# Loading the mixers' first rows, weights and constants during the projections, in a sparse-attention, retention and gated-delta step

## The chip, the cores and the metric

The kernel is one program on one core of a Trainium2 chip. The metric is the device time of one execution in microseconds (us). TensorE (PE) multiplies matrices, VectorE (DVE), ScalarE (ACT) and GpSimd (POOL) work on the tiles, and SyncE (SP) issues most of the transfers. SP, ACT and POOL each run their own list of instructions in order, so an instruction that waits for a semaphore holds everything behind it on that engine.

## What is computed

Two layers run on 2048 prompt tokens and on 8 sequences of 4 sample tokens each, whose past keys and values lie in a paged cache. The first layer has sparse attention (an index score picks 256 keys for each query) beside retention; the second is a gated delta rule. Only the first layer is touched here:

```python
def reference(x_prompt, x_sample, cache_k, cache_v, cache_kidx, ...):
    qa, ka, va, iq, ik, iw, za, qb, kb, vb, zb = ab_project(rmsnorm(yp, norm_w[layer]), pos_p, w_in_ab[j])
    oa = dsa_prompt(qa, ka, va, iq, ik, iw, topk_p)
    ob, r_new = retention_chunked(qb, kb, vb, zeros)
    yp = yp + ab_output(oa, za, ob, zb, gn_ret[j], w_out_ab[j])
    ...                     # the same for the samples, with dsa_sample over the pages
```

`ab_project` multiplies the normed rows by `w_in_ab` (1024 x 3140). The first 1092 columns are q, k, v and the index parts of the attention (part A), the other 2048 are the gates and the retention's q, k, v (part B).

## The kernel before

The program is a chain of stages. Each stage is a block of its own: at its end all engines meet, all semaphores are set back (L4106 to L4109), and the next stage begins. Two stages matter here.

**`layer0_project`** (L142) makes part A for 17 tiles of 128 rows (16 of the prompt, one of the samples). Per tile t: SP loads x (`rows`, L197); ACT squares and sums the row (`norm`, L237), POOL makes 1/rms (`rstd`, L323 and L324), ACT scales; PE transposes the tile (`turn`, L284), DVE multiplies by the norm weights on the way out of PSUM into `hT` (L277), PE multiplies by `w_all` in three cuts of 512, 512 and 68 columns (`project`, L293), ACT copies the result into `pr_out` (`evacuate`, L249), and SP stores `hT` and `pr_out` to DRAM (L224, L204). `w_all` is loaded once, in 8 transfers for each cut (L216). Beside this, the stage copies the samples' cache pages into DRAM tables, 128 pages of each kind: SP the index keys (L176), ACT the values (L192), POOL the keys (L185), eight pages per tile and engine. PE's order is turn(0), then for each t: turn(t + 1), project(t). POOL's order is, for each t: rstd(t), eight key pages. SP ends the stage by waiting for all stores and all pages (L227 to L233).

**`layer0_mixers`** (L501) makes part B from the stored `hT` and does the attention and the retention. Its order is written by hand: `mixers_order` (L342) gives every step a place (a number), and each engine runs its steps sorted by place; tile n's steps lie around 100 n. The steps named here are: `load` (L1418: part A's rows into `pra`, the rope tables, and with tile 0 nine constants, L1434), `load_h` (L1436: a tile of `hT`, into `hT_ahead` or `vst`), `load_w` (L1443: one block of part B's weights, 2 x 128 rows by 512 columns, 512 KB, into one of four places of `wb`), `project` (L747: four matmul records on one block; sixteen blocks for each tile of 128 rows; block u waits for its `load_w`, and `load_w` of block u waits until block u - 4 is used), `keep_b` (L917: PSUM to `prb`), `s_load` (L1453: nine small loads for the samples' index scores), `s_stage` (L1463: index pages), the samples' search for their 256th score on DVE (`s_bounds`, `s_count`, `s_rank`, L1163 to L1192), `s_store` (L1470: the samples' mask in 16 stores of 8 partitions x 2052), and `store_yb` (L1493: the retention's gated result, which waits for POOL's `gn_gate`, L1342).

The stage's first steps on SP, by place, are the loads of tile 0 (-460 for `load_h`, -413 for the first `load_w`, -401 for `load`). `store_yb` of tile f stands at 100 (f - 3) + 42, and the four `s_store` at 60, 70, 80 and 90, so that `load_w` steps stand between and behind them. The first mixers tiles (n below 0) are called the fill here: in them no attention scores run yet, and PE works mainly through part B's blocks.

Of the kernel before, what the change touches and what calls it, by code (L numbers as in the profile page):

```python
# [23 lines left out]
P = 128  # L24
D = 1024
KD = D // P
# [82 lines left out]
def after(n):  # L109

    return n + START
# [30 lines left out]
def layer0_project(nc, io, S):  # L142
# [3 lines left out]
    with ctx:  # L146
# [7 lines left out]
        pr = sb("pr_out", [P, 2, AW])  # L154
        ident = sb("ident0", [P, P])
        nw0 = sb("nw0", [P, KD])
        ssum, rstd, nhalf = sb("ssum0", [P, 2]), sb("rstd0", [P, 2]), sb("nhalf0", [P, 1])
        ptab = sb("ptab0", [1, DB * NPG], I32)
# [3 lines left out]
        block = ctx.enter_context(nc.Block())  # L162

# [31 lines left out]
        @block.sync  # L195
        def _(sp):
            def rows(t):  # L197
                if t >= 3:
                    sp.wait_ge(S["xT_ps"], after(2 * (t - 2)))
                sp.dma_start(x[:, t % 3, :], io["x_all"][t * P:(t + 1) * P, :]).then_inc(S["x0_loaded%d" % (t % 3)], 16)  # L200

            def store(t):
                sp.wait_ge(S["m_evac"], after(NA * (t + 1)))
                sp.dma_start(io["pr_all"][t * P:(t + 1) * P, 0:AW], pr[:, t % 2, :]).then_inc(S["pr_stored%d" % (t % 2)], 16)  # L204

            rows(0)
            rows(1)
            sp.dma_start(ptab[:, :], io["page_table"]).then_inc(S["ptab0_loaded"], 16)
            sp.dma_start(ident[:, :], io["ident"]).then_inc(S["c0_loaded"], 16)
            sp.dma_start(nw0[:, :], io["norm_w"][0:1, :].rearrange("a (c p) -> p (a c)", p=P),  # L210
                         allow_slow_non_contiguous=True).then_inc(S["c0_loaded"], 16)
            for n, (a, b) in enumerate(A_CUTS):
                if n == 2:
                    rows(2)
                for c in range(KD):
                    sp.dma_start(w_all[:, c, a:b], io["w_in_ab"][c * P:(c + 1) * P, a:b]).then_inc(S["w0_loaded%d" % n], 16)  # L216
            sp.wait_ge(S["ptab0_loaded"], after(16))
            for t in range(NT + 1):
                if 3 <= t + 2 <= NT:
                    rows(t + 2)  # L220
                if t < len(eighths):
                    index_pages(sp, *eighths[t])
                sp.wait_ge(S["hT_sb"], after(2 * t + 2))
                sp.dma_start(io["hT_all"][t * P:(t + 1) * P, :], hT[:, t % 3, :, :].rearrange("p c t -> p (c t)"))\  # L224
                  .then_inc(S["hT_stored%d" % (t % 3)], 16)
                store(t)
            sp.wait_ge(S["idx_kept"], after(16 * DB * NPG))  # L227
            sp.wait_ge(S["late_values"], 16 * DB * NPG)
            sp.wait_ge(S["value_kept"], after(16 * DB * NPG))
            for k in range(2):  # L230
                sp.wait_ge(S["pr_stored%d" % k], after(16 * len(range(k, NT + 1, 2))))
            for k in range(3):
                sp.wait_ge(S["hT_stored%d" % k], after(16 * len(range(k, NT + 1, 3))))  # L233

        @block.scalar
        def _(act):
# [12 lines left out]
            def evacuate(t):  # L249
                act.wait_ge(S["pr_stored%d" % (t % 2)], after(16 * (t // 2)))  # L250
                for n, (a, b) in enumerate(A_CUTS):
                    u = NA * t + n
                    act.wait_ge(S["m_ps"], after(u + 1))
                    act.copy(pr[:, t % 2, a:b], PA[u % 6][:, 0:b - a]).then_inc(S["m_evac"], 1)

            act.wait_ge(S["c0_loaded"], after(32))
# [26 lines left out]
        def _(pe):  # L283
# [9 lines left out]
            def project(t):  # L293
                pe.wait_ge(S["hT_sb"], after(2 * t + 2))
                for n, (a, b) in enumerate(A_CUTS):
# [12 lines left out]
            for t in range(NT + 1):  # L308
                if t + 1 <= NT:
                    turn(t + 1)  # L310
                project(t)

        @block.gpsimd
        def _(pool):
# [4 lines left out]
            for t in range(NT + 1):  # L319
# [6 lines left out]
                if t < len(eighths):  # L326
                    key_pages(pool, *eighths[t])
# [14 lines left out]
def mixers_order():  # L342
# [6 lines left out]
    for n in range(-4, NT):  # L349
        b = 100.0 * n  # L350
        f = n + 3
        if 0 <= f < NT:
            add(b - (83 if f else 101), "sp", "load", f)
# [23 lines left out]
            add(b + 42, "sp", "store_yb", f)  # L377
# [9 lines left out]
        if g <= NT:  # L387
            add(b - (60 if g <= TWO_H else 5), "sp", "load_h", g)
# [55 lines left out]
def sample_steps(add):  # L444
# [21 lines left out]
    for i in range(HB):  # L466
        add(60 + 10 * i, "sp", "s_store", i)
# [33 lines left out]
def layer0_mixers(nc, io, S):  # L501
    ctx = ExitStack()
    with ctx:
# [3 lines left out]
        pra, prb = sb("pra", [P, AW]), sb("prb", [P, ABW - AW])  # L507
        hT, wb = sb("hT_ahead", [P, KD, P]), sb("wb", [P, 4, 2, CH])
# [7 lines left out]
        ident, cmask = sb("ident", [P, P]), sb("cmask_t", [P, P])  # L516
        rmask = sb("rmask_t", [P, RH * P])
        qdec, kdec, cdec2 = sb("qdec_t", [P, 4 * P]), sb("kdec_t", [P, RH]), sb("cdec2_t", [P, 2])
        pow2, kside = sb("pow2_t", [P, STEPS + 1]), sb("kside_t", [P, NT])
        ropea, ropeb = sb("ropea_t", [P, 2, NHEADS17, 16]), sb("ropeb_t", [P, 2, HD])  # L520
        gng = sb("gng", [P, RH * RV])
# [91 lines left out]
        def _(pe):  # L613
            def turn_q(f):
                pe.wait_ge(S["roped"], nth("rope", f))
                if f == 0:
                    pe.wait_ge(S["c_loaded"], after(16 * 9))
# [69 lines left out]
            def s_turn():  # L687
                pe.wait_ge(S["s_roped"], after(1))
                pe.wait_ge(S["c_loaded"], after(16 * 9))
# [58 lines left out]
            def project(g, n, q):  # L748
                u = unit("project", g, n, q)
                if (n, q) == (0, 0):  # L750
                    pe.wait_ge(S["h_loaded"], after(16 * (g + 1)))
                if q == 0 and u:
                    pe.wait_ge(S["b_kept"], after(max(u // 4 - 1, 0) if g < FILL else u // 4))
                pe.wait_ge(S["w_loaded%d" % (u % 4)], after(16 * (u // 4 + 1)))
# [104 lines left out]
        def _(act):  # L859
# [57 lines left out]
            def keep_b(g, n):  # L917
                a, b = B_CUTS[B_TURN[n]]
# [52 lines left out]
            act.wait_ge(S["c_loaded"], after(16 * 9))  # L971
# [35 lines left out]
        def _(dve):  # L1007
# [228 lines left out]
            dve.wait_ge(S["c_loaded"], after(16 * 9))  # L1236
# [45 lines left out]
        def _(pool):  # L1282
            link, fresh = link_in(pool, S["pool_link"])

            def rope(f):
                pool.wait_ge(S["a_loaded"], after(48 * (f + 1)))
# [103 lines left out]
            pool.wait_ge(S["c_loaded"], after(16 * 9))  # L1390
# [26 lines left out]
        def _(sp):  # L1417
            def load(f):  # L1418
                rows = slice(f * P, (f + 1) * P)
                if f:  # L1420
                    sp.wait_ge(S["kv_stored"], after(48 * f))
                    sp.wait_ge(S["values_kept"], nth("values", f - 1))
                    sp.wait_ge(S["k_turned"], nth("turn_k", f - 1))
# [5 lines left out]
                if f == 0:  # L1429
                    for dst, src in ((ident[:, :], io["ident"]), (rmask[:, :], io["rmask"]),  # L1430
                                     (qdec[:, :], io["qdec4"]), (kdec[:, :], io["kdec"]),
                                     (cdec2[:, :], io["cdec2"]), (pow2[:, :], io["pow2"]), (cmask[:, :], io["cmask"]),
                                     (kside[:, :], io["kside"]), (gng[:, :], io["gn_ret"].partition_broadcast(P))):
                        sp.dma_start(dst, src, allow_slow_non_contiguous=True).then_inc(S["c_loaded"], 16)  # L1434

            def load_h(g):  # L1436
                if g:
                    last = g - 1 if g > TWO_H else g - 2
                    if last >= 0:
                        sp.wait_ge(S["projected"], nth("project", last, 3, 3))  # L1440
# [3 lines left out]
            def load_w(g, n, q):  # L1444
                u = unit("load_w", g, n, q)
                a, b = B_CUTS[B_TURN[n]]
                if u >= 4:
                    sp.wait_ge(S["projected"], after(u - 3))
# [128 lines left out]
    ptab0_loaded rstd0_ready ss0_ready value_kept w0_loaded0 w0_loaded1 w0_loaded2 x0_loaded0 x0_loaded1 x0_loaded2 x0_scaled xT_ps"""  # L1577
LAYER0_SIGNALS = """
    a_gated a_loaded a_out b_copied b_kept b_turned bounded c_loaded causal_ready counted exp_done
# [33 lines left out]
LINKS = "act_link dve_link pool_link late_values"  # L1613
# [2479 lines left out]
def hybrid_step(nc, io):  # L4093
    ctx = ExitStack()
    with ctx:
# [37 lines left out]
        layer0_project(nc, io, signals(PROJECT_SIGNALS))  # L4133
        layer0_mixers(nc, io, signals(LAYER0_SIGNALS))
# [67 lines left out]
```

## Time and profile before

| | us |
|---|---|
| median of 3 runs (lowest, highest) | 3490.69 (3488.24, 3498.69) |
| the profiled execution | 3500.4 |
| its span, first to last instruction | 3498.8 |
| PE busy in the span | 3158.2 (90%) |
| DVE, ACT, POOL busy | 1832.4, 1366.4, 899.4 |
| mean granted TensorE clock | 0.954 |

A line of the timeline has the start, the duration, the engine, the source line, the operation with what it writes and reads, how many records it merges, and in brackets the idle time of the engine before it with what ended it. Lines with SPq, ACTq or POOLq are of the engine's sequencer: the issue of a transfer, not the transfer. A line of the waits has who waited for what, the sum, how often, and the longest. A line of the transfers has the issues, KB each, and the median from the start of the issue to landing. TensorE records of 128x512 take 0.44 us each at its full level (2.4 GHz) when nothing holds it.

### The profile page before, as it was taken

What the parts mean: (1) busy time and instruction counts of PE and PEld (TensorE: products, weight loads), DVE (VectorE), ACT (ScalarE), POOL (GpSimd) and SP (SyncE); (2) the same over time, 40 slices, a digit from 0 to 9 for tenths busy, and PEclk for the clock granted to TensorE, in tenths of its full rate; (3) what the DMA queues carried; (4) which work ended last, traced back from release to release, by engine and by line L of the source; (5) the groups of instructions that cost most, each with busy time, mean ns of one, the idle gap of its engine ahead of it and who ended that gap; (6) DMA issues with size and microseconds to landing.
All of it is one profiled execution on the core that took longest, in us unless ns stands there. A gap on an engine that the chain in (4) does not pass through costs nothing. (4 is left out here: it accounts for less than half of the span.)

```text
span 3498.8 us, 46915 instructions
## 1 busy us (share of the span) xinstructions
PE 3158.2 (90%) x15557; PEld 1727.9 (49%) x15557; DVE 1832.4 (52%) x3700; ACT 1366.4 (39%) x2789; POOL 899.4 (26%) x1776
## 2 busy tenths in 40 slices
PE   7998888989998989978777999999999969898998
PEld 3553443444444444444444444444444446666664
DVE  0000395768887888884231441531522757667663
ACT  1220113666666767677422111121121334434442
POOL 3331133232222212100000000000000367765771
PEclk9999989999999999999978999999999989998999
DMA  5565666654443333310167111021111242234211
GB/s 184 172 189 194 220 213 198 199 159 151 150 146 124 121 113 101 118 47 29 36 234 279 40 57 69 27 67 55 30 61 34 65 157 75 103 97 130 94 61 67
DMA packets 260748, 408.21 MB, mean 117 GB/s; under 512 B 48024, under 2 KB 131393, under 8 KB 259233
## 3 DMA queue, kind: packets, MB, share of 16 engines
q1 hardware_dynamic: 237988, 388.50, 34.3%
q0 software_dynamic: 4096, 8.40, 1.0%
q10 hardware_dynamic: 18432, 8.40, 0.9%
q8 instruction: 125, 2.05, 0.2%
q14 instruction: 107, 0.88, 0.1%
HBM read 324.31 MB, written 103.82 MB: 122 GB/s over the span
## 5 line engine op out<-in xcount | busy, mean ns | idle before, releaser
L2522 PE MATMUL QB<-hT,w_c 128*128 128x512 f32 x1024 | 452.2, 596 | 0.0
L756 PE MATMUL PB<-wb,hT_ahead 128*128 128x512 f32 x832 | 420.5, 632 | 26.9 <-DMA wb<-in_w_in_ab 22.9
L2522 PEld LDWEIGHTS QB<-hT,w_c 128*128 128x128 f32 x1024 | 191.2, 191 | 219.5 <-issue 219.5
L302 PE MATMUL P0A<-w_all,hT 128*128 128x512 f32 (+1 forms) x816 | 267.2, 487 | 0.0
L945 ACT COPY ptT<-PT 128x512 f32<-128x512 f32 (+3 forms) x320 | 164.0, 519 | 250.6 <-PE PT L767 250.3
L2373 PE MATMUL QA<-arena,hT 128*128 128x512 f32 (+1 forms) x768 | 254.0, 486 | 6.7 <-DMA arena<-in_w_in_c 3.1
L3574 PE MATMUL RPJ<-w_co,oT 128*128 128x512 f32 x544 | 248.8, 607 | 4.2 <-ACT oT L3742 3.2
L756 PEld LDWEIGHTS PB<-wb,hT_ahead 128*128 128x128 f32 x832 | 150.4, 200 | 187.5 <-issue 160.0
L903 ACT ACTIVATE signs_out<-isc,mid 128x512 bf16<-128x512 f32 (+6 forms) x168 | 229.5, 1366 | 28.2 <-DVE mid L1046 27.1
L1060 DVE TENSOR_SCALAR_CACHE_REDUCE band<-isc,mid 128x384 bf16<-128x384 f32 (+6 forms) x168 | 236.4, 1407 | 1.3
L3152 POOL TENSOR_SCALAR stat<-stat 128x1 f32<-128x1 f32 x16 | 3.1, 192 | 817.9 <-POOLq L122 817.9
L745 PE MATMUL PS<-kT,qT 64*128 64x512 f32 (+3 forms) x544 | 156.8, 602 | 61.2 <-DVE mxc L1108 60.8
L767 PE MATMUL PT<-ident,sm 128*128 128x128 f32 x1088 | 179.7, 285 | 30.3 <-ACT sm L935 25.1
L302 PEld LDWEIGHTS P0A<-w_all,hT 128*128 128x128 f32 x816 | 135.7, 192 | 131.0 <-issue 131.0
L767 PEld LDWEIGHTS PT<-ident,sm 128*128 128x128 f32 x1088 | 122.7, 142 | 153.4 <-issue 84.4
L4068 POOL TENSOR_TENSOR arena<-arena 128x60 f32<-128x60 f32 (+24 forms) x465 | 167.2, 360 | 118.0 <-DVE arena L3921 83.9
L2738 ACT COPY raw<-QB 128x512 f32<-128x512 f32 x64 | 37.5, 586 | 396.6 <-PE QB L2522 396.6
L2373 PEld LDWEIGHTS QA<-arena,hT 128*128 128x128 f32 x768 | 128.0, 192 | 130.2 <-issue 130.2
L1108 DVE CUSTOM_DVE_ANT_0 sm<-PS,mb 128x512 f32<-128x512 f32 (+3 forms) x272 | 154.0, 603 | 58.7 <-PE PS L745 58.5
L4071 POOL TENSOR_TENSOR arena<-arena 128x60 f32<-128x60 f32 (+24 forms) x465 | 168.0, 361 | 36.4
L935 ACT ACTIVATE sm<-sm,negm 128x128 f32<-128x128 f32 (+15 forms) x128 | 152.5, 1192 | 57.7 <-DVE negm L1120 29.2
L783 PE MATMUL PO<-ptT,vst 128*64 128x128 f32 x2176 | 156.9, 283 | 18.1 <-ACT ptT L945 18.1
(539 smaller groups left out, 5319.3 us busy)
## 6 DMA issues: line engine op xcount, KB each, us to landing
wb<-in_w_in_ab SPq DMA_DIRECT2D x272, 512.0 KB, 3.9
out_c_all<-crow SPq DMA_DIRECT2D x256, 64.0 KB, 1.7
out_pr_all<-pr_out SPq DMA_DIRECT2D x17, 546.0 KB, 3.4
pra<-out_pr_all SPq DMA_DIRECT2D x16, 546.0 KB, 4.6
x_rows<-in_x_all SPq DMA_DIRECT2D x17, 512.0 KB, 5.7
out_hT_all<-hT SPq DMA_DIRECT2D x17, 512.0 KB, 2.9
arena<-out_c_all SPq DMA_DIRECT2D x17, 512.0 KB, 5.1
arena<-out_gc_rows SPq DMA_DIRECT2D x17, 512.0 KB, 3.7
```

Source lines behind the costliest of these rows:

```text
L302: ins = pe.matmul(PA[u % 6][:, 0:b - a], hT[:, t % 3, c, :], w_all[:, c, a:b], start=(c == 0), stop=(c == KD - 1))
L756: ins = pe.matmul(b_bank(g, n)[:, :], h_of(g)[:, 2 * q + k, :], wb[:, u % 4, k, :], start=(q == 0 and k == 0), stop=(q == 3 and k == 1))
L767: ins = pe.transpose(PT[v % 2][:, k * P:(k + 1) * P], sm[:, 2 * (r % 2) + a, c * CH + k * P:c * CH + (k + 1) * P], ident[:, :])
L783: ins = pe.matmul(PO[a * HD:(a + 1) * HD, r * P:(r + 1) * P], vst[:, 4 * c + k, a * HD:(a + 1) * HD], ptT[:, (v + a) % 4, k * P:(k + 1) * ...
L903: act.activation(signs[:, 0:W], isc[:, s % 3, 0:W], ACT.Sign, bias=mid[:, s % 3:s % 3 + 1], scale=1.0, accum_out=cnt[:, s % 3:s % 3 + 1]). ...
L945: act.copy(ptT[:, v % 4, 0:w], PT[v % 2][:, 0:w]).then_inc(S["p_copied"], 1)
L1060: link(dve.tensor_scalar(band[:, 0:W], isc[:, k, 0:W], m, 0.0, ALU.is_gt, ALU.add, accum_out=above_it))
L2373: ins = pe.matmul(PA[n % 2][:, 0:b - a], h, w_z[:, c, a:b], start=(c == 0), stop=(c == KD - 1))
L2522: ins = pe.matmul(PB[b % 2][:, 0:N], w_c[:, c, b * P:(b + 1) * P], hT[:, c, 0:N], start=(c == 0), stop=(c == KD - 1))
L3574: ins = pe.matmul(PJ[:, :], oT[:, c, :], w_co[:, c, n * 512:(n + 1) * 512], start=(c == 0), stop=(c == KD - 1))
L4068: link(pool.tensor_tensor(xtmp[:, 0:cl, 0:n], T[:, t % 2, j + 1:SB, j].unsqueeze(1).to_broadcast([P, cl, n]), Xs[:, t % 2, 0:cl, j:j + 1]. ...
L4071: ins = pool.tensor_tensor(Xs[:, t % 2, 0:cl, j + 1:SB], Xs[:, t % 2, 0:cl, j + 1:SB], xtmp[:, 0:cl, 0:n], ALU.subtract)
```

## The change

1. `shared_buffers` holds `pra`, `hT_ahead`, `wb`, `prb`, `ident`, the constants and the rope tables over both stages. During the projections SP loads the constants and tile 0's rope tables (behind tile 12's stores), tile 0's `hT` and part A rows (behind tile 13's) and the first four weight blocks (behind tile 14's). The mixers' steps for these loads go, with the waits on them. The stage's end waits for these loads, but no longer for the store of tile 16's rows; that one gets a semaphore of its own, `late_rows`, on which `keep_b(0, 0)` (`prb` is now also the even tiles' `pr_out`) and `s_load` wait.
2. In the projections PE does cut 0 of tile t ahead of turn(t + 1), and cuts 1 and 2 behind it. POOL's key pages of tile t come behind rstd(t + 2). ACT's `norm(0)` doesn't wait for the norm weights any more, and a one-column Square ahead of it brings ScalarE's table load forward.
3. `store_yb` of tiles 0 to 5 moves from +42 to +70, and the `s_store` steps from 60, 70, 80, 90 to 71, 75, 79, 83.

```diff
-def layer0_project(nc, io, S):
+def shared_buffers(nc, ctx):
...
+    return {"pra": sb("pra", [P, AW]), "hT": sb("hT_ahead", [P, KD, P]), "wb": sb("wb", [P, 4, 2, CH]),
+            "prb": sb("prb", [P, ABW - AW]), "ident": sb("ident", [P, P]), "cmask": sb("cmask_t", [P, P]),
...
+def layer0_project(nc, io, S, both):
...
             def store(t):
                 sp.wait_ge(S["m_evac"], after(NA * (t + 1)))
-                sp.dma_start(io["pr_all"][t * P:(t + 1) * P, 0:AW], pr[:, t % 2, :]).then_inc(S["pr_stored%d" % (t % 2)], 16)
+                done = S["late_rows"] if t == NT else S["pr_stored%d" % (t % 2)]
+                sp.dma_start(io["pr_all"][t * P:(t + 1) * P, 0:AW], pr_of(t)[:, 0:AW]).then_inc(done, 16)
...
+            def rows_ahead():
+                sp.wait_ge(S["hT_stored0"], after(16))
+                sp.dma_start(both["hT"][:, :, :].rearrange("p c t -> p (c t)"), io["hT_all"][0:P, :])\
+                  .then_inc(S["ahead_loaded"], 16)
+                sp.wait_ge(S["pr_stored0"], after(16))
+                sp.dma_start(both["pra"][:, :], io["pr_all"][0:P, 0:AW]).then_inc(S["ahead_loaded"], 16)
+
+            def weights_ahead():
+                a, b = B_CUTS[B_TURN[0]]
+                for q in range(4):
+                    sp.dma_start(both["wb"][:, q, :, :],
...
+                if t == NT - 4:
+                    constants_ahead()
+                elif t == NT - 3:
+                    rows_ahead()
+                elif t == NT - 2:
+                    weights_ahead()
+            sp.wait_ge(S["ahead_loaded"], after(16 * (N_AHEAD - 1)))
...
-            act.wait_ge(S["c0_loaded"], after(32))
+            act.wait_ge(S["n0_ready"], after(1))
+            act.activation(first[:, :], nhalf[:, :], ACT.Square)
             norm(0)
...
             for t in range(NT + 1):
+                project(t, range(1))
                 if t + 1 <= NT:
                     turn(t + 1)
-                project(t)
+                project(t, range(1, NA))
...
-                if t < len(eighths):
-                    key_pages(pool, *eighths[t])
+                if t >= 2 and t - 2 < len(eighths):
+                    key_pages(pool, *eighths[t - 2])
+            for t in range(NT - 1, len(eighths)):
+                key_pages(pool, *eighths[t])
...
-            add(b - (83 if f else 101), "sp", "load", f)
+            if f:
+                add(b - 83, "sp", "load", f)
...
-            add(b + 42, "sp", "store_yb", f)
+            add(b + (70 if f <= FILL + 1 else 42), "sp", "store_yb", f)
...
-                add(b + 8 + 5.5 * k - 21, "sp", "load_w", g, k // 4, k % 4)
+                if g or k >= 4:
+                    add(b + 8 + 5.5 * k - 21, "sp", "load_w", g, k // 4, k % 4)
...
-        add(60 + 10 * i, "sp", "s_store", i)
+        add(71 + 4 * i, "sp", "s_store", i)
...
             def keep_b(g, n):
+                if (g, n) == (0, 0):
+                    act.wait_ge(S["late_rows"], 16)
...
             def s_load():
                 rows = slice(SEQ, SEQ + SR)
+                sp.wait_ge(S["late_rows"], 16)
```

**PE, the start of the projections.** Before (P0T is the bank of the transposes, P0A0 to P0A2 those of cuts 0 to 2):

```order
L290 MATMUL P0T0<-ident0,x_rows 128x128 x4
L290 MATMUL P0T1<-ident0,x_rows 128x128 x4
L290 MATMUL P0T0<-ident0,x_rows 128x128 x4
L290 MATMUL P0T1<-ident0,x_rows 128x128 x4
L302 MATMUL P0A0<-w_all,hT 128x512 x8
L302 MATMUL P0A1<-w_all,hT 128x512 x8
L302 MATMUL P0A2<-w_all,hT 128x68 x8
```

and now:

```order
L345 MATMUL P0T0<-ident,x_rows 128x128 x4
L345 MATMUL P0T1<-ident,x_rows 128x128 x4
L358 MATMUL P0A0<-w_all,hT 128x512 x8
L345 MATMUL P0T0<-ident,x_rows 128x128 x4
L345 MATMUL P0T1<-ident,x_rows 128x128 x4
L358 MATMUL P0A1<-w_all,hT 128x512 x8
L358 MATMUL P0A2<-w_all,hT 128x68 x8
```

Cut 0 of tile 0 now stands ahead of the second tile's transposes.

**SP, from the last row store of the projections into the mixers.** Before, the rows behind the branch that opens the mixers (L1416):

```order
L1441 DMA hT_ahead<-out_hT_all 128x1024
L1449 DMA wb<-in_w_in_ab 128x2x512 x3
L1424 DMA pra<-out_pr_all 128x1092
L1425 DMA ropea_t<-in_ropea 128x544
L1427 DMA ropeb_t<-in_ropeb 128x128
L1434 DMA ident<-in_ident 128x128
...
L1434 DMA gng<-in_gn_ret 128x512
L1449 DMA wb<-in_w_in_ab 128x2x512 x4
L1455 DMA ptT<-out_pr_all 32x324
```

and now:

```order
L226 DMA out_pr_all<-prb 128x1092
L162 UNCONDITIONAL_BRANCH
L4162 UNCONDITIONAL_BRANCH
L4158 ISA x18
L4161 UNCONDITIONAL_BRANCH
L1474 UNCONDITIONAL_BRANCH
L1498 DMA wb<-in_w_in_ab 128x2x512 x3
L1505 DMA ptT<-out_pr_all 32x324
...
L1511 DMA ptT<-out_pr_all 32x1 x4
L1498 DMA wb<-in_w_in_ab 128x2x512 x3
```

The thirteen loads ahead of the old L1449 x4 and the first four blocks are gone from here; the blocks named are now the fifth to the seventh, then the nine small loads, then the eighth to the tenth.

**SP, the samples' mask (8x2052).** Before:

```order
L1449 DMA wb<-in_w_in_ab 128x2x512 x4
L1441 DMA vst<-out_hT_all 128x1024
L1495 DMA out_yab_all<-yb 128x512
L1449 DMA wb<-in_w_in_ab 128x2x512 x4
L1474 DMA out_mb_s<-isc 8x2052 x4
L1449 DMA wb<-in_w_in_ab 128x2x512 x2
L1474 DMA out_mb_s<-isc 8x2052 x8
L1449 DMA wb<-in_w_in_ab 128x2x512
L1474 DMA out_mb_s<-isc 8x2052 x4
L1449 DMA wb<-in_w_in_ab 128x2x512 x3
```

and now:

```order
L1498 DMA wb<-in_w_in_ab 128x2x512 x4
L1491 DMA vst<-out_hT_all 128x1024
L1498 DMA wb<-in_w_in_ab 128x2x512 x6
L1545 DMA out_yab_all<-yb 128x512
L1524 DMA out_mb_s<-isc 8x2052 x16
L1498 DMA wb<-in_w_in_ab 128x2x512 x4
```

The store of `yb` went from ahead of six weight blocks to behind them, and the sixteen mask stores now stand together ahead of the next tile's four blocks.

## Rows read from the trace of the kernel before

**Rows 1.** stretch, us, busy us of PE, PEld, DVE, ACT, POOL; PEclk, DMA, GB/s

```profile
26.80:304.70 277.90, 277.90 (x938) 146.74 (x936) 20.14 (x32) 54.03 (x93) 93.45 (x149) 1.00 0.54 165
...
421.70:532.10 110.40, 87.87 (x298) 43.10 (x298) 103.14 (x151) 16.54 (x36) 34.47 (x42) 0.91 0.69 217
```

**Rows 2.** PE in order of time, start to the mixers' first blocks

```profile
12.50 1.94 PE L290 MATMUL P0T<-ident,x_rows 128*128 128x128 f32 x8 [12.50 <-ACT x_rows L246]
25.08 1.97 PE L290 MATMUL P0T<-ident,x_rows 128*128 128x128 f32 x8 [10.64 <-ACT x_rows L246]
26.84 17.16 PE L302 MATMUL P0A<-w_all,hT 128*128 128x512 f32 x48
43.84 1.04 PE L290 MATMUL P0T<-ident,x_rows 128*128 128x128 f32 x8
...
273.56 31.15 PE L302 MATMUL P0A<-w_all,hT 128*128 128x512 f32 x96
316.31 7.24 PE L756 MATMUL PB<-wb,hT_ahead 128*128 128x512 f32 x12 [11.59 <-DMA wb<-in_w_in_ab]
326.88 3.65 PE L756 MATMUL PB<-wb,hT_ahead 128*128 128x512 f32 x4 [3.34 <-DMA wb<-in_w_in_ab]
```

**Rows 3.** ACT and POOL in order of time, first tiles

```profile
8.99 1.06 ACT L242 ACTIVATE squares<-x_rows 128x1024 f32<-128x1024 f32 x1 [1.82 <-DMA nw<-in_norm_w]
...
23.27 0.57 POOL L324 TENSOR_TENSOR rstd<-rstd,nhalf 128x1 f32<-128x1 f32 x1
```

**Rows 4.** landing of cut 0's last weights (issue 8.26) and cut 1's (12.51)

```profile
w_all<-in_w_in_ab SPq DMA_DIRECT2D x1, 256.0 KB, 6.4
...
w_all<-in_w_in_ab SPq DMA_DIRECT2D x1, 256.0 KB, 7.9
```

**Rows 5.** POOL's key page copies, all 128: ns min/median/max, first and last start

```profile
L185 POOL DMA_DIRECT2D out_g_k<-in_cache_k x128: 684/687/944, 12.5 to 266.4; - x128
```

**Rows 6.** what SP waited for, 300 to 340

```profile
SPq L233 <- DMA out_pr_all<-pr_out: 2.3, 1, 2.3
```

**Rows 7.** SP's issues in order of time, the mixers' first

```profile
311.52 0.34 SPq L1441 DMA_DIRECT2D hT_ahead<-out_hT_all  x1
...
323.99 0.52 SPq L1455 DMA_DIRECT2D ptT<-out_pr_all  x1
...
326.86 1.81 SPq L1461 DMA_DIRECT2D ptT<-out_pr_all  x4
```

**Rows 8.** PE in order of time, 440 to 470

```profile
443.97 7.03 PE L756 MATMUL PO<-wb,hT_ahead 128*128 128x512 f32 x16
...
460.83 6.66 PE L756 MATMUL PB<-wb,hT_ahead 128*128 128x512 f32 x8 [6.39 <-DMA wb<-in_w_in_ab]
```

**Rows 9.** landing of weight blocks: issue at 570.13; 35 from 300 to 420

```profile
wb<-in_w_in_ab SPq DMA_DIRECT2D x1, 512.0 KB, 6.0
...
wb<-in_w_in_ab SPq DMA_DIRECT2D x35, 512.0 KB, 4.7
```

**Rows 10.** what PE waited for, 340 to 421

```profile
PE PB L756 <- DMA wb<-in_w_in_ab: 1.3, 2, 0.7
```

**Rows 11.** what SP waited for, 440 to 500 (last of three)

```profile
SPq L1495 <- POOL yb L1351: 10.9, 2, 6.2
```

**Rows 12.** what DVE waited for, 421.7 to 532.1 (second of two)

```profile
DVE attm L1197 <- PE PX L670: 3.8, 1, 3.8
```

**Rows 13.** SP's mask stores and the weights between, in order of time

```profile
557.19 1.44 SPq L1474 DMA_DIRECT2D out_mb_s<-isc  x4
...
563.07 7.02 SPq L1474 DMA_DIRECT2D out_mb_s<-isc  x8
570.13 1.22 SPq L1449 DMA_DIRECT2D wb<-in_w_in_ab  x1
```

**Rows 14.** PE in order of time, the first block of tile 5

```profile
576.24 3.55 PE L756 MATMUL PB<-wb,vst 128*128 128x512 f32 x4 [3.18 <-DMA wb<-in_w_in_ab]
```

**Rows 15.** the sixteen mask stores: issue ns min/median/max

```profile
L1474 SPq DMA_DIRECT2D out_mb_s<-isc x16: 291/425/2185, 557.2 to 573.5; - x16
```

More of the change, by code:

```diff
@@ L230, in _ @@
             for k in range(2):
-                sp.wait_ge(S["pr_stored%d" % k], after(16 * len(range(k, NT + 1, 2))))
+                sp.wait_ge(S["pr_stored%d" % k], after(16 * len(range(k, NT, 2))))
             for k in range(3):
@@ L291, in turn, with project @@
                     ins.then_inc(S["xT_ps"], 1)
-            def project(t):
+            def project(t, cuts):
                 pe.wait_ge(S["hT_sb"], after(2 * t + 2))
-                for n, (a, b) in enumerate(A_CUTS):
+                for n in cuts:
+                    a, b = A_CUTS[n]
                     u = NA * t + n
@@ L749, in project @@
                 u = unit("project", g, n, q)
-                if (n, q) == (0, 0):
-                    pe.wait_ge(S["h_loaded"], after(16 * (g + 1)))
+                if g and (n, q) == (0, 0):
+                    pe.wait_ge(S["h_loaded"], after(16 * g))
                 if q == 0 and u:
                     pe.wait_ge(S["b_kept"], after(max(u // 4 - 1, 0) if g < FILL else u // 4))
-                pe.wait_ge(S["w_loaded%d" % (u % 4)], after(16 * (u // 4 + 1)))
+                if u >= 4:
+                    pe.wait_ge(S["w_loaded%d" % (u % 4)], after(16 * (u // 4)))
                 for k in range(2):
@@ L1285, in rope @@
             def rope(f):
-                pool.wait_ge(S["a_loaded"], after(48 * (f + 1)))
+                if f:
+                    pool.wait_ge(S["a_loaded"], after(48 * f))
                 pool.wait_ge(S["b_kept"], nth("keep_b", f, 0))
@@ L1419, in load @@
                 rows = slice(f * P, (f + 1) * P)
[L1420 to L1423, printed above, removed]
+                sp.wait_ge(S["kv_stored"], after(48 * f))
+                sp.wait_ge(S["values_kept"], nth("values", f - 1))
+                sp.wait_ge(S["k_turned"], nth("turn_k", f - 1))
                 sp.dma_start(pra[:, :], io["pr_all"][rows, 0:AW]).then_inc(S["a_loaded"], 16)
@@ L1428, in load @@
                   .then_inc(S["a_loaded"], 16)
[L1429 to L1434, printed above, removed]
             def load_h(g):
[L1437 to L1440, printed above, removed]
+                last = g - 1 if g > TWO_H else g - 2
+                if last >= 0:
+                    sp.wait_ge(S["projected"], nth("project", last, 3, 3))
                 sp.dma_start(h_of(g).rearrange("p c t -> p (c t)"), io["hT_all"][g * P:(g + 1) * P, :])\
@@ L1444, in load_w @@
             def load_w(g, n, q):
[L1445 removed]
+                u = unit("load_w", g, n, q) + 4
                 a, b = B_CUTS[B_TURN[n]]
[L1447 to L1448 removed]
+                sp.wait_ge(S["projected"], after(u - 3))
                 sp.dma_start(wb[:, u % 4, :, :],
@@ L4131, in signals @@
             return given | links
-        layer0_project(nc, io, signals(PROJECT_SIGNALS))
-        layer0_mixers(nc, io, signals(LAYER0_SIGNALS))
+        with ExitStack() as held:
+            both = shared_buffers(nc, held)
+            layer0_project(nc, io, signals(PROJECT_SIGNALS), both)
+            layer0_mixers(nc, io, signals(LAYER0_SIGNALS), both)
         layer0_samples(nc, io, signals(SAMPLES_SIGNALS))
```

59 lines of the change are left out of this document (37 added, 22 removed).

## The prediction

> **What bounds the kernel now.** I read the busy time by stretch first, then PE in order of time, and at each gap of PE the waits, SP's issues and the landing times. In the projections PE is busy for the whole stretch (277.90 of 277.90 us) [rows 1], so what it gains is when it starts and what follows its end. It starts late: the transposes of tile 0 run at 12.50, those of tile 1 at 25.08 after 10.64 us of idle, and only then, at 26.84, the first product; at the end PE stops at 273.56 + 31.15 = 304.71 and the mixers' first block starts at 316.31, 11.59 idle; the fourth block waits another 3.34 for its weights [rows 2]. In the fill it is DVE that is full, 103.14 us of 110.40 from 421.7 to 532.1, with PE at 87.87 [rows 1]. So the change touches three places: two where PE waits for loads, and one where DVE is the bound. The times are of one execution, 3500.4 us, which lies 9.7 above the median of the runs; I make the sum against it and take the difference off the median.
>
> **Start of the projections.** The second tile's transposes wait for its row scale, which POOL makes at 23.27, behind eight page copies [rows 3]. The change moves the copies behind the scale of two tiles later, and puts cut 0 of tile 0 ahead of these transposes. What ends last then is cut 0's weights: the last of its eight transfers is issued at 8.26 and lands 6.4 later, at 14.7 [rows 4]. Tile 0's rows are ready before that: its first square no longer waits 1.82 us for the norm weights [rows 3], so its transposes come at 10.7 or before and end by 12.6 (1.94 long). Cut 1's last weights land at 12.51 + 7.9 = 20.4 [rows 4]; PE asks for them after cut 0 and the transposes, later than 22. So the first product moves from 26.84 to 14.7, and the transposes of tile 1 now stand behind it, 0.9 net (43.84 to the next product in a tile of 16.35): 26.84 - 14.7 - 0.9 = **-11.3**. It can't be more than -13.3 (start at 12.6), and is -5.5 if PE gets going only with cut 1's landing at 20.4. PE's first records ran at the lower level of its clock in either order (17.16 for tile 0), so that doesn't enter.
>
> **What is moved beside it, at no cost.** The sixteen loads ahead (4.2 MB) are issued by SP beside the projections, some 8 us of issue over three tiles; the DMA engines are 0.54 busy there [rows 1]. The key pages end two tiles later against PE: 266.4 + 2 x 16.35 - 11.3 = 287.8 at the latest [rows 5], and SP closes the stage at 304.7 + 0.6 - 11.3 = 294. Six us are the cover; beyond, each us late costs one.
>
> **The opening of the mixers.** SP waited 2.3 us for the last row store [rows 6] and issued its first load at 311.52 [rows 7]. Without that wait the engines would have opened the stage at 309.2, and PE now needs no load for four blocks: it starts there instead of at 316.31, **-7.0**. It is nothing if another closing wait ends as late, and can't be more, since the setting back of the semaphores stays.
>
> **The fifth to the tenth block.** The stall of 3.34 at the fourth block goes, but another comes. A block takes 1.76 us at the full clock (7.03 for four, [rows 8]); three from a cold start take 7.24, and a block right after a stall 3.65 [rows 2], the level of 1.2 GHz. SP's order is now: blocks 5, 6, 7, nine small loads, block 8. Block 7's load waits until block 3 is used, 7.24 after the start; the nine take from 323.99 to 328.67, 4.7 [rows 7]; so block 8 is issued at +12.4 and lands 4.7 later [rows 9], at +17.1, where PE would take it at 7.24 + 4 x 1.76 = +14.3. It ends at +20.7 if the stall of 2.8 brings the clock down. Before, blocks 1 to 8 ended at 326.88 + 3.65 + 7.03 = 337.6, +21.2. That leaves -0.5, and the two waits behind it, 1.3 in sum [rows 10], have no ground left, as blocks 9 and 10 are issued with block 8: **-1.8**. It is +1.0 if block 8 lands after 6.0 us [rows 9] and the 1.3 stay, and -3.5 if the clock holds.
>
> **The store of yb.** SP stood 6.2 us before tile 1's yb [rows 11] with the weights of blocks 11 and on behind it; PE then waited 6.39 for them and ran the next two blocks in 6.66 instead of 3.5 [rows 8]. Moved behind six blocks, SP finds yb done, and PE is some 9 us earlier. But DVE, with the samples' search, is the bound here: it waited for PE only 3.8 us [rows 12]. So I count **-3.8**; nothing, if new waits on weights take PE's lead; more is not there to be had.
>
> **The mask stores.** Sixteen stores now stand in a row ahead of tile 5's first block. Before, the first four took 1.44 to issue and the next eight 7.02 [rows 13]. The queue is full after some four, and then SP is held 0.88 for each. With 1.44 + 12 x 0.88 = 12.0 from 563.07, the block is issued at 575.1 instead of 570.13, and lands 6.0 later [rows 9], at 581.1; PE took it at 576.24, after a stall of 3.18 [rows 14]: **+4.9**. The ends are -3.0 (no hold: issued at 563.07 + 16 x 0.36 = 568.8, landing at 574.8, 1.4 earlier and without the slow block's 1.6) and +6.9 (0.88 for all sixteen). I take 12.0 because the same sixteen stores took that before, split by the weights. Here the Trainium skill ("DMA: Bandwidth & Descriptors", Rules for kernel authors) speaks otherwise: a transfer whose outer dimension is 8 runs on at most 8 of the 16 engines. By that page's 27 GiB/s for each engine the sixteen stores would be an estimated 4.5 us of engine time, less than SP takes to issue them, and the sum would come out at the -26.9 of the first rival. The row, 7.02 for eight, is three times slower than that, and I go by the row.
>
> **Sum.** -11.3 - 7.0 - 1.8 - 3.8 + 4.9 = -19.0: 3500.4 becomes 3481.4, and the median of 3490.7 becomes **3471.7**. What lies behind the fill starts earlier as a whole; the order of PE, DVE, ACT and POOL in the mixers is unchanged, and SP's moves end with tile 5.
>
> **Rivals.**
> 1. *The stores pass as fast as they are issued* (0.36 each): -11.3 - 7.0 - 1.8 - 3.8 - 3.0 = -26.9, 3463.8. For it: the weights in flight may have held the queue, not the stores. Against: the 7.02.
> 2. *The fill takes it back.* Block 8 stalls at its worse end (+1.0), PE's lead is spent on new waits (0 for yb), the stores cost +6.9: -10.4, 3480.3. For it: DVE is full there, and loads land in 4.7 to 6.0 against 5.3 (three blocks).
> 3. *The early start does only half of what it says*: PE's first product comes with cut 1's landing, -5.5 instead of -11.3: -13.2, 3477.5. For it: the queue was full at that time, and landings there grew from 6.4 to 7.9 [rows 4].
> 4. *Slower than before.* Where the full queue holds SP for c us a store, tile 5's first block is later by 563.07 + 16 c + 6.0 - 576.24 = 16 c - 7.2; the other terms give -23.9. The gain is gone at c = 1.95. The median issue was 0.43, but the longest 2.19 [rows 15]; at that c the time is 35.0 - 7.2 - 23.9 = +3.9, 3494.6. Against it: the mean of the sixteen was 0.75.
>
> **How the numbers follow.** Forecast 0.55, rivals 0.18, 0.13, 0.09 and 0.05. A measurement of this kernel tells about 0.3% (10.5 us) from no change, so 3480.2 is the line. Forecast and rival 1 lie under it but for some 0.02, rival 3 mostly, rival 2 about half: faster 0.84, within 0.13, slower 0.03 (rival 4 mostly comes out just inside). The best ends of all terms give 3460 and the worst of the likely ones, with the start at -5.5, 3486; leaving out a tenth on each side: 3460 to 3483.
>
> **What would show it.** Right: PE's first product at 14 to 15, the projections' end at 293 to 294, 4 to 5 us of idle before the mixers, one stall of 2 to 4 us at the eighth block, no wait of DVE for the retention's state product of tile 2, and a stall of about 8 us before tile 5's first block. Wrong, step by step: a first product after 20; more than 6 us of idle before the mixers; weight stalls still there beside tile 2's blocks; SP through the sixteen stores in 6 us. The forecast as a whole fails if the mixers' later tiles, whose order is unchanged, come out longer or shorter by more than 5 us.

## The result, and the profile after

| | us |
|---|---|
| before, median of 12 runs beside the change | 3496.61 (3488.24 to 3505.27) |
| the change, median of 12 runs | 3483.66 (3474.02 to 3496.96) |
| ratio, 95% interval | 0.9965 [0.995, 0.9981] |
| the profiled execution of the change, and its span | 3478.6, 3477.0 |

The ratio is worth -12.2 us, with an interval from -17.5 to -6.6; -19.0 was forecast, and the median lies 0.7 above the range. Runs of one kernel fall into two bunches some 12 to 15 us apart, by the clock that the last stage is granted, which the change doesn't touch: these are two profiles of the changed kernel, that of after (span 3477.0) and one taken later (3493.2), from 2900 to the end (columns as in [rows 1]):

```profile
2900.00:3470.00 570.00, 519.43 (x3801) 360.92 (x3799) 363.55 (x656) 231.96 (x503) 361.85 (x914) 0.96 0.27 90
```

```profile
2900.00:3488.00 588.00, 543.09 (x3798) 378.04 (x3796) 363.54 (x655) 233.91 (x505) 360.55 (x916) 0.91 0.26 88
```

At 0.91 PE is busy 543.09 us there, at 0.96 519.43. So I read each term off the traces up to tile 5, ahead of all that, and set the sum beside the ratios. A mark is of one execution: the samples' transposes below lie between 327.8 and 331.1 in the eight profiles that have the change's order up to there, so a term is good to a microsecond or two, not to its tenths.

PE of the change in order of time, from the start to the samples' transposes (answers to [rows 2]):

```profile
13.81 9.38 PE L358 MATMUL P0A<-w_all,hT 128*128 128x512 f32 x16 [2.51 <-issue]
23.02 1.04 PE L345 MATMUL P0T<-ident,x_rows 128*128 128x128 f32 x8
...
269.83 24.29 PE L358 MATMUL P0A<-w_all,hT 128*128 128x512 f32 x80
298.72 8.58 PE L814 MATMUL PB<-wb,hT_ahead 128*128 128x512 f32 x16 [4.60 <-PEq L4161]
307.14 3.60 PE L814 MATMUL PO<-wb,hT_ahead 128*128 128x512 f32 x8
310.98 1.98 PE L814 MATMUL PO<-wb,hT_ahead 128*128 128x512 f32 x4 [0.25 <-DMA wb<-in_w_in_ab]
315.33 3.67 PE L814 MATMUL PO<-wb,hT_ahead 128*128 128x512 f32 x4 [2.36 <-DMA wb<-in_w_in_ab]
...
329.32 0.21 PE L139 MATMUL PS<-ident,ptT 32*64 32x32 f32 x1
```

The first product is at 13.81 (26.84 before), the projections end at 269.83 + 24.29 = 294.12 (304.71), and the idle time ahead of the mixers is 4.60 (11.59), ended by PE's own sequencer and no longer by a DMA. The stall of 3.34 at the fourth block is gone, and 0.25 + 2.36 stand at the seventh and eighth.

Three marks behind that, on PE: the samples' transposes, the prompt's first scores (64x128) and those of the next tile (64x256). In the kernel before:

```profile
349.50 0.21 PE L139 MATMUL PS<-ident,ptT 32*64 32x32 f32 x1
...
532.47 1.00 PE L745 MATMUL PS<-kT,qT 64*128 64x128 f32 x4 [5.73 <-DVE mxc L1108]
...
598.49 1.04 PE L745 MATMUL PS<-kT,qT 64*128 64x256 f32 x4 [1.38 <-DVE mxc L1108]
```

and in the change, with tile 5's first block between (answers to [rows 14]):

```profile
508.06 1.00 PE L802 MATMUL PS<-kT,qT 64*128 64x128 f32 x4 [8.91 <-DVE mxc L1167]
...
560.49 3.75 PE L814 MATMUL PB<-wb,vst 128*128 128x512 f32 x4 [12.22 <-DMA wb<-in_w_in_ab]
...
583.15 1.04 PE L802 MATMUL PS<-kT,qT 64*128 64x256 f32 x4 [1.38 <-DVE mxc L1167]
```

At 329.32 the change is 20.2 ahead, at 508.06 24.4, at 560.49 15.8, at 583.15 15.3. What was won up to the search is there; 9 us of it are lost at one place, the stall of 12.22 before tile 5's first block (3.18 before). SP's issues there (answers to [rows 13]):

```profile
537.82 0.47 SPq L1545 DMA_DIRECT2D out_yab_all<-yb  x1
538.33 16.08 SPq L1524 DMA_DIRECT2D out_mb_s<-isc  x16
554.45 3.32 SPq L1498 DMA_DIRECT2D wb<-in_w_in_ab  x4
```

The sixteen stores hold SP for 16.08, 1.0 each in the mean, and the block that PE wants is issued behind them. They are not held from the first one on. The same row in two windows:

```profile
538.33 0.71 SPq L1524 DMA_DIRECT2D out_mb_s<-isc  x2
```

```profile
539.09 15.32 SPq L1524 DMA_DIRECT2D out_mb_s<-isc  x14
```

Two pass as they are issued, and the fourteen behind them take 1.1 each. By windows, the six weight blocks ahead of the stores and then the stores (columns as in [rows 1]):

```profile
524.02:537.80 13.78, 12.25 (x40) 4.70 (x40) 8.69 (x28) 3.77 (x13) 10.55 (x13) 1.00 0.73 214
540.00:552.00 12.00, 7.58 (x31) 3.21 (x29) 5.65 (x22) 3.00 (x8) 2.05 (x5) 0.95 0.57 113
```

While stores alone are issued the core moves half of what it moved for the weights.

### The profile page after: what moved, and what is told of

The parts are those of the page before. It is cut to its first block and busy times, and to the rows that moved or that the text cites. A ratio compares the mean times of both kernels' runs of the same rounds, so it can differ in the third digit from the quotient of the medians.

```text
span 3477.0 us, 46925 instructions
## 1 busy us (share of the span) xinstructions
PE 3148.5 (91%) x15557; PEld 1722.9 (50%) x15557; DVE 1831.1 (53%) x3700; ACT 1364.6 (39%) x2790; POOL 895.3 (26%) x1776
## 5 line engine op out<-in xcount | busy, mean ns | idle before, releaser
L825 PE MATMUL PT<-ident,sm 128*128 128x128 f32 x1088 | 180.1, 286 | 30.6 <-ACT sm L995 25.5
```

The source lines that it names most:

```text
L825: ins = pe.transpose(PT[v % 2][:, k * P:(k + 1) * P], sm[:, 2 * (r % 2) + a, c * CH + k * P:c * CH + (k + 1) * P], ident[:, :])
```

## The experiments

Eleven runs, in the order in which they ran. "Scores" is the start of the 64x256 scores, the third mark above; the column behind it is what that is ahead of before (598.49).

| version | sixteen stores on SP, us | tile 5's first block | scores | ahead | ratio to before, 95% interval |
|---|---|---|---|---|---|
| the change | 16.08 | 560.49 | 583.15 | 15.3 | 0.9965 [0.995, 0.9981] |
| e1_interleaved | 8.74 | 554.98 | 578.62 | 19.9 | 0.9930 [0.9909, 0.9951] |
| e2_spread | 2.86 + 8.09 + 3.57 | 552.75 | 575.77 | 22.7 | 0.9948 [0.9930, 0.9966] |
| e3_yb_back | 15.74 | 564.02 | 586.98 | 11.5 | 0.9967 [0.995, 0.9985] |
| e4_again | 15.46 | 560.85 | 583.77 | 14.7 | 0.9938 [0.9918, 0.9959] |
| e5_order_alone | split, as before | 564.41 | 586.58 | 11.9 | 0.9971 [0.9952, 0.9991] |
| e6_stores_alone | 15.61 | 583.58 | 606.89 | -8.4 | 1.0015 [0.9995, 1.0035] |
| e7_pairs | 10.11 | 554.58 | 577.64 | 20.9 | one run |
| e8_best | 8.39 | 549.18 | 570.24 | 28.3 | 0.9927 [0.9900, 0.9954] |
| e9_ahead_alone | split, as before | 567.53 | 591.11 | 7.4 | 0.9993 [0.9977, 1.001] |
| e10_best2 | 9.18 | 551.06 | 573.04 | 25.5 | 0.9912 [0.9887, 0.9938] |
| e11_change_beside | 16.19 | 563.05 | 585.60 | 12.9 | 0.9966 [0.9952, 0.9981] |

**e1_interleaved: the order of the sixteen stores.**

```diff
 for r in range(4):
-    sp.dma_start(io["mb_s"][SR * i + 2 * DT * r:...], isc[2 * DT * i:2 * DT * (i + 1), 1, :])
+    sp.dma_start(io["mb_s"][SR * r + 2 * DT * i:...], isc[2 * DT * r:2 * DT * (r + 1), 1, :])
```

> The same sixteen mask stores at the same place, but four in a row now read four different groups of eight partitions instead of the same one. Theory A (a store of eight partitions costs 1.0 us wherever it stands): SP again takes about 16.1 us for the sixteen, tile 5's first block starts at 560.5 and the time is that of the change. Theory B (stores in a row that read the same eight partitions go one behind the other, those of different groups side by side): the sixteen take 5 to 8 us, tile 5's first block starts at 549 to 552, and the time is 8 to 11 us below that of the change, 3472 to 3476 beside 3483.7.

SP, and PE's first block of tile 5:

```profile
541.12 8.74 SPq L1524 DMA_DIRECT2D out_mb_s<-isc  x16
```

```profile
554.98 3.75 PE L814 MATMUL PB<-wb,vst 128*128 128x512 f32 x4 [3.92 <-DMA wb<-in_w_in_ab]
```

The same bytes in the same number of transfers took 8.74 instead of 16.08; the stall fell from 12.22 to 3.92. Theory A is out. The 8.74 lies above the 5 to 8 of theory B, and the block came later than the 549 to 552 expected, as this run was also 2 to 3 us behind the change's profile from the prompt's first scores on. Its median of 3472.6 is only 2 below that of e4 beside it, so the time alone could not have told it.

**e2_spread: the old places.** `add(71 + 4 * i, ...)` back to `add(60 + 10 * i, ...)`.

> The change with the stores of the mask back at 60, 70, 80 and 90, the weights between them. Theory A (the place of the stores is the whole loss): tile 5's first block starts at 551 to 553, as before less 24.4, its stall falls from 12.2 to about 3, and the time is 8 to 9 us below that of the change. Theory B (the sixteen hold the queue for 16 us wherever they stand, and what doesn't wait before the first block waits at the blocks behind it): the stall is divided over several blocks of tiles 4 and 5 and the time stays within 3 us of the change.

```profile
552.75 3.75 PE L814 MATMUL PB<-wb,vst 128*128 128x512 f32 x4 [4.44 <-DMA wb<-in_w_in_ab]
```

The block is where theory A put it, with a stall of 4.44 where about 3 was expected, and the next scores are 7.4 ahead of the change's. The median, 3476.1, lies 7.6 below the change's first, but e4 beside it had 3474.6: the place is shown by the trace, its worth in the whole time is not.

**e3_yb_back: the store of yb at +42 for all tiles.** `(70 if f <= FILL + 1 else 42)` back to `42`.

> The change with the stores of yb back at +42. Theory A (DVE is the bound there): PE stalls some 6 us again beside tile 1's yb, DVE waits 3.8 us for the state product of tile 2, the prompt's first scores product starts 3.8 later than in the change (511.9 instead of 508.1), and the time is 3.8 us above the change. Theory B (the store's place is worth more, as SP's stalls also delay tile 4's weights): 6 to 9 us above the change. Theory C (what SP loses there is hidden behind the mask stores): the time of the change.

PE beside tile 1's yb, and DVE's wait for the state product of tile 2:

```profile
442.48 5.38 PE L814 MATMUL PB<-wb,hT_ahead 128*128 128x512 f32 x8 [4.98 <-DMA wb<-in_w_in_ab]
```

```profile
462.58 0.76 DVE L1256 TENSOR_TENSOR attm<-PX,rmask_t 128x256 f32<-128x256 f32 x2 [1.05 <-PE PX L728]
```

PE's stall is back (6.39 before), but DVE waits 1.05, not 3.8; in the change it doesn't wait there at all. The first scores came at 512.8, beside 508.1, 509.0 and 510.4 in three profiles of the change: 2.4 to 4.8 later. Part of that was there before yb (the samples' transposes at 331.1 beside 329.3 to 330.2). From the samples' transposes to the first scores, the eight profiles with yb moved take 178.0 to 180.3, the five with yb at its old place (this one, before, e5, e6, e9) 181.1 to 183.1: 2.7 less in the mean. The time doesn't tell it from the change. So this move is there, and worth somewhat less than theory A's 3.8.

**e4_again: the change, unaltered.**

> The changed kernel, unaltered, beside the others. Theory A (the profile's gain of 21.8 us is partly luck of TensorE's granted clock, as the spans of the twelve runs lie in two bunches, at clocks of 0.957 to 0.960 and 0.950 to 0.952): the order of work has the same starts up to the mixers' fourth tile within 0.5 us, the median is again 10 to 15 us below before, and the times lie again in two bunches some 13 us apart. Theory B (the gain is the profile's 21.8): median 20 to 23 below before.

The marks repeat within 1.0 up to the first scores (0.5 was expected): the sixteen stores 15.46, the stall 11.74, the scores 14.7 ahead. The median was 21.1 below before here and 11 to 13 below in the two other series of twelve: all six executions had a mean clock of 0.956 to 0.958. The two bunches expected did not come here; they came back in e11.

**e5_order_alone: before with the projections' new order alone** (cut 0 first, key pages two tiles later, the early Square).

> The kernel before with the second part of the change alone: cut 0 ahead of the next tile's transposes, key pages two tiles later, the early Square; nothing is loaded ahead and SP's orders are the old ones. Theory A (the start is a term by itself): first product at 13.8 to 14.7, the projections end at 294 (304.71 before), the mixers' first block at 305 to 306 (316.31 before), and the time is 10 to 11 us below before. Theory B (the start pays only together with the loads ahead, as the key pages or SP's last stores then end the stage): the idle time before the mixers grows from 11.6 to 15 or more, and the time is less than 6 us below before.

```profile
13.73 9.18 PE L305 MATMUL P0A<-w_all,hT 128*128 128x512 f32 x16 [2.33 <-issue]
...
305.41 8.39 PE L762 MATMUL PB<-wb,hT_ahead 128*128 128x512 f32 x12 [11.57 <-DMA wb<-in_w_in_ab]
```

The marks are theory A's: the start moves by itself, the projections end at 293.84, and the idle time ahead of the mixers stays (11.57). The ratio is worth -10.1, with an interval from -16.8 to -3.1, and the medians differ by 6.0: the time agrees with theory A's 10 to 11, but doesn't rule out less.

**e6_stores_alone: before with `s_store` at 71, 75, 79, 83 alone.**

> The kernel before with the four s_store steps at 71, 75, 79, 83 and nothing else. Theory A (sixteen in a row cost 1.0 us each, in any order of the rest): SP takes 15.5 to 16.1 for them, tile 5's first block starts at 584 to 586 instead of 576.2, the search of the tiles behind it is 8 to 9 later, and the time is about 8 us above before. Theory B (the cost needs the six blocks that the moved store of yb puts ahead of them): they take 12 or less, tile 5's first block starts below 581, and the time is within 4 us of before.

```profile
561.97 15.61 SPq L1474 DMA_DIRECT2D out_mb_s<-isc  x16
```

```profile
583.58 3.75 PE L756 MATMUL PB<-wb,vst 128*128 128x512 f32 x4 [11.16 <-DMA wb<-in_w_in_ab]
```

15.61, the block at 583.58 (584 to 586 expected), and the scores are 8.4 behind before: the loss does not need the moved store of yb. The interval of the ratio (-1.7 to +12.2 us) holds 8 and also 0.

**e7_pairs: two groups of partitions by turns.** The stores' index is `j, q = 2 * (i // 2) + r % 2, 2 * (i % 2) + r // 2` for partitions and rows.

> The change with the sixteen stores at their place, but in the order of two groups of eight partitions by turns (one store of the first, one of the second, eight times over both pairs). Theory A (stores of the same partitions go one behind the other, two groups go two at a time): SP takes 9 to 13 us for the sixteen, between the 15.5 to 16.1 of the change and the 8.7 of four groups by turns, and tile 5's first block starts at 554 to 558. Theory B (what helped with four groups was something else, such as the order of the rows written): 15 to 16 us, or 8.7 again.

```profile
539.12 10.11 SPq L1525 DMA_DIRECT2D out_mb_s<-isc  x16
```

```profile
554.58 3.75 PE L814 MATMUL PB<-wb,vst 128*128 128x512 f32 x4 [5.52 <-DMA wb<-in_w_in_ab]
```

16.08, 10.11, 8.74 for one, two and four groups: theory A, with a falling return.

These orders also change which rows of `mb_s` are written one after the other, so by themselves they don't tell partitions from rows. The packets in the trace do. Each store is eight packets of 8208 bytes, one for each row, and never more than eight of them are in flight. A packet takes 0.31 us at its fastest; the median is 1.13 in the change, 0.50 in e7 and 0.31 in e1. In the change the rows written run on without a break through all sixteen stores, while the partitions change at every fourth. Taken by eights in order of start, the packets of the first, fifth, ninth and thirteenth store took 0.39, 0.72, 0.51 and 0.50 in the mean, those two places behind them 1.25, 1.23, 1.26 and 1.26; e3, e4, e6 and e11 show the same beat. So stores that read the same partitions slow each other's packets, to some four times 0.31, and a change of partitions frees them; the rows written, which run on evenly, can't make this beat.

**e8_best: four groups by turns, stores at `104 + i`, the samples' small loads at -362.**

> The change with four groups of partitions by turns, the stores moved behind tile 5's first four blocks (104 to 107), and the samples' nine small loads moved from -380 to -362, behind three more blocks. Theory A (both stalls are waits on SP's order alone): no wait of over 1 us at the eighth block, nor at tile 5's first block, which starts at 546 to 550; the search behind it is 26 to 29 us ahead of before, and the time is 8 to 12 below the change as timed beside it in the last call. Theory B (the stores then hold the blocks behind them): tile 5's first block is early, but its fifth to eighth block wait 3 to 8 us for weights, and the time is that of the change with four groups by turns (3472.6).

```profile
321.53 5.09 PE L814 MATMUL PB<-wb,hT_ahead 128*128 128x512 f32 x8 [2.84 <-DMA wb<-in_w_in_ab]
...
549.18 1.88 PE L814 MATMUL PB<-wb,vst 128*128 128x512 f32 x4
```

No wait at tile 5's first block, which also runs at the full clock (1.88 instead of 3.75), and 0.44 at most at the blocks behind it: 13 us ahead of the change at the scores. The small loads' move gave nothing: the wait went from the eighth to the eleventh block, 2.84. The median of 3477.2 missed the 8 to 12 below the change of that earlier series (3474.6); by the ratios, 0.9927 beside e4's 0.9938, it is some 4 us faster, with intervals that overlap. So the whole time doesn't show here what the marks show.

**e9_ahead_alone: before with the loads ahead and `late_rows` alone.**

> The kernel before with the first part of the change alone: constants, tile 0's rows and the first four weight blocks loaded during the projections, late_rows; the projections' order, the stores of yb and of the mask are the old ones. Theory A (this part is a term by itself): the idle time ahead of the mixers' first block falls from 11.6 to 4.6 to 5.0, the stall at the fourth block goes and one of 2 to 3 comes at the eighth, the samples' transposes are 8.5 to 10 us ahead of before, and the time is 9 to 10 us below before. Theory B (the loads ahead slow the projections' own loads or stores): the projections end later than the 304.7 of before by 2 or more, and the gain is below 7.

SP's issues behind tile 12's stores (the first of ten loads of constants and rope tables, and the rows load behind all ten), and PE:

```profile
241.09 0.43 SPq L235 DMA_DIRECT2D rmask_t<-in_rmask  x1
...
246.46 0.68 SPq L221 DMA_DIRECT2D x_rows<-in_x_all  x1
```

```profile
258.31 1.09 PE L344 MATMUL P0T<-ident,x_rows 128*128 128x128 f32 x8 [1.54 <-ACT x_rows L300]
...
311.71 10.00 PE L810 MATMUL PB<-wb,hT_ahead 128*128 128x512 f32 x16 [4.56 <-PEq L4157]
...
329.38 1.98 PE L810 MATMUL PO<-wb,hT_ahead 128*128 128x512 f32 x4 [2.39 <-DMA wb<-in_w_in_ab]
```

The opening is theory A's to the tenth (4.56, and 2.39 at the eighth block); the projections end at 307.14, 2.4 late, as theory B has it: the ten loads stand for 5.4 us ahead of a tile's rows on SP, and two transposes wait 1.54 and 0.18. These waits are 1.7 of the 2.4; another 0.6 is the first tile, long before the loads, which took 17.63 instead of 17.00. The samples' transposes are 6.6 ahead. In the change no transpose waits there, as cut 0 now stands ahead of them: the end is 294.12, beside 305.41 - 11.57 = 293.84 in e5 without the loads. The time, 0.9993, shows no gain that can be told from none.

**e10_best2: as e8, with the small loads back at -380**, and **e11_change_beside: the change on the same chip.**

> As the last version (four groups by turns, stores behind tile 5's first four blocks), but with the nine small loads back at -380. Theory A (moving the small loads only moved their wait three blocks on, 2.84 instead of 2.17 to 2.36): the stall is at the eighth block again and not at the eleventh, the samples' transposes start within 1 us of the 329.3 of the change, there is no wait at tile 5's first block, tile 5 is 28 to 30 us ahead of before, and the time is within 3 us of the last version's. Theory B (the small loads' move was worth its 2 us): 2 to 3 us above it.

> The changed kernel again, for its time beside the two others on one chip. If tile 5's first block is the only place where the versions differ, its time is 10 to 14 us above that of the version with the stores moved; if most of it is given back behind tile 5, less than 5.

```profile
316.89 1.99 PE L814 MATMUL PO<-wb,hT_ahead 128*128 128x512 f32 x4 [2.09 <-DMA wb<-in_w_in_ab]
```

The stall is at the eighth block again (2.09), and the samples' transposes are at 330.4, 1.1 behind the change's. There is no wait at tile 5's first block, and one of 1.36 four blocks later. At the scores the version is 25.5 ahead of before, less than the 28 to 30 expected (e10 was 2.3 behind e8 at the prompt's first scores already), and 12.6 ahead of the change beside it. The median is 3469.3, 7.9 below e8's where 3 was expected; the ratios, 0.9912 and 0.9927, are some 5 us apart with intervals that overlap. No trace shows a difference of that size, and I take it for the spread of the runs.

e11's median is 20.1 above e10's, where 10 to 14 was expected. The ratios of e10 and e11, 0.9912 and 0.9966, have intervals that don't meet: taking the groups by turns and moving the stores behind the blocks make a version that is faster than both kernels, by some 19 us against the change (the difference of the ratios). The traces show less: 12.6 at the scores, and 9.0 at the first product of `state` and `qkT` (2876.3 and 2885.3). Where the rest is was not settled.

## Why the prediction was wrong, by its own steps

**Start of the projections, -11.3.** Measured -10.6 (294.12). The first product came at 13.81, 0.9 ahead of the row that I took as the limit. The prediction said that the slow first records don't enter, as they run so in either order; but the sixteen of cut 0 took 9.21, 2.2 more than later ones, where before the first tile lost 1.5. Each tile behind it also took 16.40 instead of 16.35. So the number is near in part because these misses cancel. e5 shows the start by itself.

**At no cost beside it.** True in the change, but not for the reasons given. I counted SP's issue time against the DMA engines' share, not what stood behind it on SP, a tile's rows; e9 shows the 1.7 us of waits which that costs in the old order. And the cover of six us for the key pages was nearly used up: POOL's last one was issued at 292.26, not 287.8 at the latest, and landed 2.2 later, at 294.46, when SP had only just issued its last store (294.40). That it cost nothing was luck.

**The opening, -7.0.** 4.60 idle instead of 11.59: -7.0. e9 shows it without the new order.

**Blocks 5 to 10, -1.8.** -20.2 + 10.6 + 7.0 = -2.6 at the samples' transposes; the stall is at the eighth block, 2.36 where I had 2.8. (The term's worse end is +0.8 by its own numbers, -0.5 + 1.3, not +1.0.)

**The store of yb, -3.8.** From there to the prompt's first scores the change gained 4.2, and DVE's wait is gone. The mechanism held; over all profiles the move is worth 2.7 (under e3), so the size was somewhat too large and this profile a favourable one.

**The mask stores, +4.9: this step failed.** It said "The queue is full after some four, and then SP is held 0.88 for each", 12.0 for sixteen; they took 16.08. The 0.88 is a mean over stores of two kinds. Of the eight in 7.02, by windows of the trace before:

```profile
563.07 1.22 SPq L1474 DMA_DIRECT2D out_mb_s<-isc  x3
```

```profile
564.33 4.77 SPq L1474 DMA_DIRECT2D out_mb_s<-isc  x3
```

```profile
569.14 0.95 SPq L1474 DMA_DIRECT2D out_mb_s<-isc  x2
```

Five passed at 0.31 to 0.45, and three were held for 1.6 each in the mean. Part of the hold fell on the weight blocks between the stores, whose issues took 1.61, 0.83 and 1.22 instead of 0.37. In a row there are no such blocks: two stores passed, and fourteen took 1.1 each; from the first packet to the end of the last the sixteen took 16.2, 1.0 each. The six blocks ahead had not filled the queue, as each of them was issued in 0.37. Tile 5's first block was issued at 554.45, and by the forecast's 575.1 less the 24.4 gained it should have been 550.7: 3.7 late, and +8.7 instead of +4.9 at the block, +9.1 at the scores. The formula of the fourth rival, 16 c - 7.2, gives 8.9 at the mean c = 1.0: its form held, and my upper end (0.88 for all) was too low. The first rival, by which they pass as issued, is out, and so is the estimate of 4.5 us that stood beside it: eight packets in flight was right, but each was slowed.

**What sets the store's price.** The partitions that follow each other in the queue (under e7). The Trainium skill ("SBUF — State Buffer", Door 1: The DMA port swizzle) has four neighbouring partitions on one DMA port of 27.2 GB/s; eight then lie on two, and by that page one store of 65.7 KB would be an estimated 1.2 us, two groups 0.6 each, four 0.3. The traces have 1.0, 0.63 and 0.55: near it for one and two groups, not for four. What holds SP at the last 0.55 stays open.

**Sum.** -24.4 up to the search (forecast -23.9) and +9.1 make -15.3 at the scores; the three profiles of the change have -15.3, -14.7 and -12.9. The ratio's -12.2 agrees with them. In absolute terms 3471.7 was 12.0 too low: 6.0 because the change was worth 13.0 by the medians and not 19.0, of which the stores are 4.2, and 5.9 because the median before moved from 3490.69 of three runs to 3496.61 of twelve. The range was made from the terms alone, around a median of three runs. The sign by which the forecast fails as a whole did not come: at the mixers' first transposes of `pra` (1482.56 before, 1465.91 now) the lead is 16.6. In e4 it is 22.5 there, though, 7.8 more than at the scores, so between executions the later tiles vary by more than the 5 that this sign allowed.

## What to carry to other kernels

Take the price of transfers in a row from a row where they stand in a row. A mean over some that passed free and some that were held is the price of neither, and other issues between them may carry part of the cost. The stores here, which read eight partitions each, went out faster when neighbours in the queue read different ones, and cost least behind the loads that PE waited for. Loads ahead are free only if nothing on their queue behind them has a due time: look for the next tile's rows.

## What was not expected of the hardware

Sixteen stores of 8 x 2052 took SP 16.08, 10.11 or 8.74 us by nothing but their order: packets of 0.31 us stretched to 1.26 while stores in flight read the same eight partitions. And the granted clock of an untouched last stage (0.96 or 0.91) moves this kernel's time by as much as the change did, so a term of 5 us has to be read from a mark in the trace, and better from several executions than from one.
